# RWKV preparation: decay and a tiles alternating on row halves, value gate partials on column groups, bonus summed behind the decode vectors

### What is the reference?

```python
w = -jax.nn.softplus(-(p['w0'][l] + jnp.tanh(wd) @ p['w_decay_up'][l]).astype(f32)) - 0.5
decay = jnp.exp(-jnp.exp(w))
if l == 0:
    v_first = vc
else:
    vgate = jax.nn.sigmoid(p['v0'][l - 1] + (vc @ p['w_v_down'][l - 1]) @ p['w_v_up'][l - 1])
    vc = vc + (v_first - vc) * vgate
a = jax.nn.sigmoid((p['a0'][l] + ad @ p['w_a_up'][l]).astype(f32))
kk = kk / jnp.maximum(jnp.sqrt(jnp.sum(kk * kk, axis=-1, keepdims=True)), 1e-12)
kc = kc.astype(f32) * (1.0 + (a - 1.0) * p['k_a'][l].astype(f32))
...
bonus = jnp.sum(r_h * k_h * p['r_k'][l], axis=-1)   # per head and token, later times v_h
```

### What does the change do?

Decay and a tiles of the same channels are issued alternately, decay on rows 0 to 63 and a on rows 64 to 127, each in banks of its own. The value gate's first step writes its four partial products to four column groups of 32 instead of summing them in one; the next step's weight is loaded four times (three more DMAs), and its contraction over 128 rows adds the partials. The decode vectors' matmuls go ahead of the bonus sums, and VectorE copies the bonus at the end of the stage.

```diff
@@ -1542,7 +1542,7 @@
             prev_rows = y_raw[0:DEC, 8 * T:8 * T + RT * P]
             w_up2 = ring[1][:, 0:512]
             w_g1, w_g2 = ring[1][:, 512:1024], ring[1][0:32, 1024:1536]
-            w_vu = ring[1][0:32, 1536:2048]
+            w_vu = ring[1][:, 1536:2048]
             w_vd = at(ring[1], 2048, HP, 32)
             with nc.Block() as block:
                 @block.sync
@@ -1627,12 +1627,18 @@
             work = at(x_raw, 0, HP, T)
             ds_ = at(ring[0], 0, DEC, HP, DC)
             decay_rate = -math.exp(-0.5)
+
+            def up_bank(ct, x):
+
+                return (2 + x) if ct % 2 == 0 else (1 - x)
+
             with nc.Block() as block:
                 @block.sync
                 def _(sp):
                     sp.dma_start(w_up2[0:64, :], L("w_decay_up")).then_inc(loaded, 16)
                     sp.dma_start(w_up2[64:128, :], L("w_a_up")).then_inc(loaded, 16)
-                    sp.dma_start(w_vu, a["w_v_up"][0]).then_inc(loaded, 16)
+                    for k in range(HP):
+                        sp.dma_start(w_vu[32 * k:32 * (k + 1), :], a["w_v_up"][0]).then_inc(loaded, 16)
                     sp.dma_start(w_vd, a["w_v_down"][0].rearrange("(k p) n -> p k n", p=P)).then_inc(loaded, 16)
                     sp.wait_ge(prev_turned, 1)
                     sp.dma_start(y3.rearrange("p k t -> p (k t)"), v_spill).then_inc(v_first_loaded, 16)
@@ -1653,7 +1659,7 @@
                     for g in range(2):
                         for b in range(DEC):
                             sp.dma_start(ds_[g * 64:(g + 1) * 64, b], sr[g, :, b]).then_inc(states_loaded, 16)
-                    sp.wait_ge(loaded, c["loaded"].base + 96)
+                    sp.wait_ge(loaded, c["loaded"].base + 144)
                     sp.wait_ge(stored, c["stored"].next(32))
 
 
@@ -1684,17 +1690,25 @@
                                    k_[:, hp, half * TH:(half + 1) * TH])
                     t.then_inc(up_made, 1)
 
-                    def up_tile(n, lhs, rows_, rhs, ct):
+                    def up_tile(n, lhs, rhs, ct):
                         for half in range(2):
-                            t = mm(pair(n)[half], lhs[rows_, ct * P:(ct + 1) * P], rhs[rows_, half * TH:(half + 1) * TH])
+                            t = mm(pair(n)[half], lhs[:, ct * P:(ct + 1) * P], rhs[:, half * TH:(half + 1) * TH])
                         t.then_inc(up_made, 1)
 
-                    pe.wait_ge(loaded, c["loaded"].base + 96)
+                    pe.wait_ge(loaded, c["loaded"].base + 144)
                     pe.wait_ge(rows_copied, 3)
-                    for n in range(1, 9):
-                        if n >= 2:
-                            pe.wait_ge(up_read, n - 1)
-                        up_tile(n, w_up2, slice(0, 64) if n < 5 else slice(64, 128), wdad, (n - 1) % 4)
+                    for ct in range(HP):
+                        if ct:
+                            pe.wait_ge(up_read, (1, 2, 4)[ct - 1])
+                        for half in range(2):
+                            for x in range(2):
+                                rows_ = slice(64 * x, 64 * (x + 1))
+                                if half == 0 and ct >= 2 and x:
+                                    pe.wait_ge(up_read, 2 * ct - 1)
+                                t = mm(pb[4 * half + up_bank(ct, x)][:, 0:TH], w_up2[rows_, ct * P:(ct + 1) * P],
+                                       wdad[rows_, half * TH:(half + 1) * TH])
+                                if half:
+                                    t.then_inc(up_made, 1)
 
                     pe.wait_ge(kk_factor, 1)
                     for ct in range(HP):
@@ -1710,27 +1724,25 @@
                     pe.wait_ge(kk_scaled, 3)
                     for half in range(2):
                         for k in range(HP):
-                            t = mm(pair(1)[half][0:32], w_vd[:, k, :], v_[:, k, half * TH:(half + 1) * TH],
-                                   start=(k == 0), stop=(k == HP - 1))
+                            t = mm(pair(1)[half][32 * k:32 * (k + 1)], w_vd[:, k, :], v_[:, k, half * TH:(half + 1) * TH])
                     t.then_inc(up_made, 1)
                     pe.wait_ge(kk_scaled, 4)
                     for ct in range(HP):
                         pe.wait_ge(up_read, 10 + max(0, ct - 1))
-                        up_tile(ct, w_vu, slice(0, 32), vdn, ct)
-
-                    pe.wait_ge(dve_for_pe, c["pe_from_dve"].next())
-                    for m in range(5):
-                        r = P if m < MT else DEC
-                        for hp in range(HP):
-                            t = mm(pb[5][0:r, m * 8 + hp * 2:m * 8 + hp * 2 + 2], y3[:, hp, m * P:m * P + r], C("pair"))
-                    t.then_inc(pe_for_dve, 1)
-                    pe.wait_ge(dve_for_pe, c["pe_from_dve"].next())
+                        up_tile(ct, w_vu, vdn, ct)
+
+                    pe.wait_ge(dve_for_pe, c["pe_from_dve"].next(2))
                     for n in range(5):
                         for hp in range(HP):
                             for g in range(2):
                                 gs, c0 = slice(g * 64, (g + 1) * 64), n % 2 * 256 + hp * DC
                                 t = mm(pb[n // 2][32 * g:32 * (g + 1), c0:c0 + DC], dvec[gs, n, hp, :], ident[gs, gs])
                     t.then_inc(pe_for_act, 1)
+                    for m in range(5):
+                        r = P if m < MT else DEC
+                        for hp in range(HP):
+                            t = mm(pb[5][0:r, m * 8 + hp * 2:m * 8 + hp * 2 + 2], y3[:, hp, m * P:m * P + r], C("pair"))
+                    t.then_inc(pe_for_dve, 1)
 
                 @block.scalar
                 def _(s):
@@ -1761,11 +1773,9 @@
                     tile(0, 0, kn, ACT.Sqrt)
                     S.sem_inc(act_for_dve, 1)
                     for n in range(1, 9):
-                        ct = (n - 1) % 4
-                        tile(n, n % 2, (z0 if n < 5 else z1)[:, ct], ACT.Sigmoid, name=PR("w0" if n < 5 else "a0")[:, ct:ct + 1])
-                        if n in (4, 8):
-                            S.sem_inc(act_for_dve, 1)
-
+                        ct, x = (n - 1) // 2, (n - 1) % 2
+                        tile(n, up_bank(ct, x), (z0, z1)[x][:, ct], ACT.Sigmoid, name=PR(("w0", "a0")[x])[:, ct:ct + 1])
+                    S.sem_inc(act_for_dve, 2)
 
                     s.wait_ge(dve_for_act, c["act_from_dve"].next())
                     for ct in range(HP):
@@ -1773,7 +1783,7 @@
                     ac(t_)
                     S.sem_inc(act_for_dve, 1)
                     
-                    tile(9, 1, vdn, ACT.Copy, rows_=32)
+                    tile(9, 1, vdn, ACT.Copy)
                     s.wait_ge(dve_for_act, c["act_from_dve"].next())
                     for ct in range(HP):
                         tile(10 + ct, ct % 2, z2[:, ct], ACT.Sigmoid, name=PR("v0")[:, ct:ct + 1])
@@ -1886,9 +1896,6 @@
                     V.sem_inc(dve_for_pe, 1)
                     dv(V.scalar_tensor_tensor(z2, kk, -1.0, z0, mult, mult))
                     V.sem_inc(dve_for_act, 1)
-                    v.wait_ge(pe_for_dve, c["dve_from_pe"].next())
-                    V.tensor_copy(bonus[:, 0:MT], at(pb[5], 0, MT, HC))
-                    dv(V.tensor_copy(bonus[0:DEC, MT], pb[5][0:DEC, MT * 8:MT * 8 + 8]))
                     v.wait_ge(act_for_dve, c["dve_from_act"].next())
                     V.tensor_tensor(z1, z1, z0, mult)
                     dv(V.tensor_tensor(k_, k_, z0, mult))
@@ -1900,7 +1907,10 @@
                         v.wait_ge(act_for_dve, c["dve_from_act"].next())
                         dv(V.tensor_tensor(tokv[1][:, nn], at(pb[i], 0, 2, 256)[0:64, 0:nn.stop - nn.start],
                                            tokv[0][:, nn].bitcast(F32), sub))
-            c["loaded"].skip(96)
+                    v.wait_ge(pe_for_dve, c["dve_from_pe"].next())
+                    V.tensor_copy(bonus[:, 0:MT], at(pb[5], 0, MT, HC))
+                    dv(V.tensor_copy(bonus[0:DEC, MT], pb[5][0:DEC, MT * 8:MT * 8 + 8]))
+            c["loaded"].skip(144)
 
             ytok = at(x_raw, 0, 5, 512)
             vtok = at(arena, 15600, 5, 512)
```

### Where does the old version spend its time?

One profiled execution on the slowest core, in us unless ns is written; L12 is line 12 of the kernel. 1 busy time (PEld: TensorE's weight loads), 2 busy tenths in 40 slices (PEclk: granted clock), 3 DMA queues, 4 the chain that ended last, 5 costly groups with the idle time before them and its releaser, 6 DMA issues. The chain is left out here.

```text
span 3092.7 us, 53427 instructions
## 1 busy us (share of the span) xinstructions
PE 2704.7 (87%) x22862; PEld 2389.3 (77%) x22862; DVE 1464.7 (47%) x2073; ACT 820.6 (27%) x1218; POOL 162.0 (5%) x102
## 2 busy tenths in 40 slices
PE   5988888997698898999969879888967979799997
PEld 3777775886588698999958768567946859799997
DVE  3344346434655665334351541744366566633443
ACT  1221214223311323333222111332241114333331
POOL 0011110300000000000000210112000000000000
PEclk9997999996599799999979879999956989899999
DMA  6222345721000341222341330656010015322232
GB/s 257 98 59 58 113 134 185 228 72 52 14 3 3 126 177 66 98 82 83 137 148 35 86 120 23 219 183 200 16 52 15 3 44 178 110 83 82 83 110 109
DMA packets 216310, 305.16 MB, mean 99 GB/s; under 512 B 28021, under 2 KB 97191, under 8 KB 214786
## 3 DMA queue, kind: packets, MB, share of 16 engines
q1 hardware_dynamic: 216066, 301.67, 29.0%
HBM read 266.49 MB, written 35.14 MB: 98 GB/s over the span
## 5 line engine op out<-in xcount | busy, mean ns | idle before, releaser
L379 PE MATMUL pb<-h_high,f_high 128*128 128x260 f32 x1984 | 401.5, 284 | 4.9 <-DVEq L2619 4.9
L379 PE MATMUL pb<-h_low,f_high 128*128 128x260 f32 x1984 | 398.6, 282 | 0.0
L379 PE MATMUL pb<-h_high,f_low 128*128 128x260 f32 x1920 | 387.7, 283 | 0.0
L554 DVE TENSOR_TENSOR w_low<-ring,w_high 128x2048 fp32r<-128x2048 f32 x66 | 151.3, 2293 | 405.7 <-ACT w_high L546 404.3
L379 PEld LDWEIGHTS pb<-h_high,f_high 128*128 128x128 f32 x1984 | 306.5, 188 | 5.3 <-issue 5.3
L379 PEld LDWEIGHTS pb<-h_low,f_high 128*128 128x128 f32 x1984 | 307.6, 189 | 0.0
L554 DVE TENSOR_TENSOR f_low<-ring,f_high 128x2048 fp32r<-128x2048 f32 x60 | 137.6, 2293 | 339.1 <-ACT h_high L548 214.2
L379 PEld LDWEIGHTS pb<-h_high,f_low 128*128 128x128 f32 x1920 | 294.5, 188 | 0.0
L757 POOL TENSOR_TENSOR g_low<-yT,g_high 128x512 fp32r<-128x512 f32 x96 | 159.9, 1670 | 1978.0 <-ACT g_high L753 1978.0
L379 PE MATMUL pb<-w_high,h_high 128*128 128x512 f32 x560 | 224.9, 402 | 20.9 <-DVEq L558 11.7
L379 PE MATMUL pb<-w_low,h_high 128*128 128x512 f32 x560 | 224.2, 400 | 0.0
(11 more groups left out here) (362 smaller groups left out, 4620.2 us busy)
## 6 DMA issues: line engine op xcount, KB each, us to landing
ring<-in_w_ff_dram SPq DMA_DIRECT2D x32, 2048.0 KB, 7.8
ring<-in_w_in_dram SPq DMA_DIRECT2D x20, 2048.0 KB, 9.1
ring<-in_w_ada_dram SPq DMA_DIRECT2D x18, 2048.0 KB, 8.1
yT<-in_w_in_dram SPq DMA_DIRECT2D x96, 256.0 KB, 3.6
arena<-in_w_ada_dram SPq DMA_DIRECT2D x9, 2048.0 KB
gate_spill_dram<-yT SPq DMA_DIRECT2D x48, 260.0 KB, 4.0
arena<-gate_spill_dram SPq DMA_DIRECT2D x12, 1040.0 KB, 5.4
arena<-in_cache_k_diff_dram SPq DMA_DIRECT2D x32, 256.0 KB, 3.1
```

The costliest lines, as they stand in the source:

```text
L379: return PE.matmul(out, lhsT, rhs, start=start, stop=stop, skip_group_check=True)
L554: t = V.tensor_tensor(ws[n % 2][1], ring[slot][:, u * 2048:(u + 1) * 2048], ws[n % 2][0].bitcast(F32), sub)
```

### How long did it take before?

| what | value |
|---|---|
| time, median of 3 runs | 3102.15 us (3101.63 to 3105.66) |
| span of the profiled execution | 3092.7 us |
| PE / DVE / ACT busy | 2704.7 us (87%) / 1464.7 us (47%) / 820.6 us (27%) |
| the changed stage, layers 1 and 2 | about 726 to 806 us and 2244 to 2323 us |
| granted clock, 2256.5 to 2271.2 us (decay and a tiles) | 0.50 |
| granted clock, 2286.3 to 2289.3 and 2289.3 to 2298.0 us (value gate) | 0.51 and 0.89 |
| granted clock, 772 to 780 us (value gate, layer 1) | 0.71 |
| DMA after the stage's weights and first values | idle from about 2252 us, first tile at 2256.6 us |

### What did the forecast say?

One stage per layer, about 80 us, was taken to be bound by waits among VectorE, ScalarE and TensorE, each ending on whichever came last. Gains 9.4 + 6.5 + 4 = 20 us gave 3082 us, 8 in 10 within 3075 to 3089.

### Faster or slower?

Faster: a run takes 0.61% less time than it did.

The changed kernel takes 3079.77 us (median of 5 runs, 3072.93 to 3082.22) against 3102.15 us (5 runs, 3088.91 to 3109.15). The ratio is 0.9939, with a 95% interval from 0.9921 to 0.9956: faster by some 19 us.

What follows compares the result with a forecast made beforehand.

Steps and rivals of the forecast that it cites:

- Decay and a: Matmuls on row halves overlap, TensorE drops from 13.8 to about 7.3 us, last sigmoid 4.7 us earlier; two layers 9.4 us.
- the floor at ScalarE: In decay and a, ScalarE sets the pace at 8 x 0.9 us once TensorE drops to about 7.3 us.
- Value gate: First step falls from 5.09 or more to 1.96 us; gain at least 4.6, at most 13, taken as 6.5 us for both layers.
- 0.9 and 3.7 us: Value gate's gain in the two layers if its four later tiles stay at clock 0.50, 1.73 us each; 4.6 us at least.
- Rows of the second step: Value gate's four later tiles stay at 1.73 us each at clock 0.50, or reach ScalarE's 0.9 us if it rises.
- Bonus: Decode vectors first, bonus copied at the end: VectorE's 4.3 us wait becomes about 2 us; gain 4 us for both layers.
- The extra loads: Three more loads cost the queue about 1.7 us of issue, inside the slack ahead of the first tile.

### Why was the prediction right?

I had forecast 3082 us, 20 us less, and 3079.8 us was measured, at a ratio of 0.9939 (0.9921 to 0.9956). The main cause is that VectorE, whose instructions follow one another through the whole stage, waits less at three places. In the second layer its waits fell from 10.53 to 5.95 us behind the decay and a tiles, from 5.18 to 3.50 us at the value gate and from 4.32 to 2.10 us at the bonus. For both layers the traces show 9.15, 6.32 and 4.45 us less around these places, 19.9 of the 21.6 us by which the two spans differ.

- **Decay and a: 9.4 us forecast, 9.15 measured.** The step was that matmuls on the two row halves overlap, as those on four column groups did in the trace before, so that TensorE's 13.8 us fall below ScalarE's 8 x 0.9 us. The trace agrees: ScalarE ran 16 activations without a gap in 7.63 us. The overlap shows at the low clock too, where 14 passes took 3.90 us in place of 6.0. The Trainium skill, TensorE: Matmul & The Clock Gate, Part 3, says that matmuls on different row groups of the array run concurrently; these 14 passes in 3.90 us agree. That the whole gain belongs to the alternation was wrong: with the old order (four decay tiles, then four a tiles) over four pairs of banks in place of two, the stretch from VectorE's last shift of v to its key scaling took 18.93 us, against 20.63 before and 16.05 after. So alternation brings 2.88 us of a layer's 4.58, and 1.7 us come without it: 1.2 us from an overlap at the one change of row half, and the rest, as far as the traces show, from banks that let TensorE run ahead.
- **What limits next.** I had put the floor at ScalarE, and it is there: TensorE now waits for ScalarE between tiles. The Trainium skill, TensorEngine Tiling (Array Packing), PSUM Bottleneck, warns that packing speeds up TensorE but not the emptying of PSUM, which may then set the pace; the 7.63 us without a gap agree.
- **Value gate: 6.5 us forecast, 6.32 measured.** The total holds, its steps less well. I counted 0.9 and 3.7 us for the case that the second step's tiles (512 channels out of the 32) stay at the low clock; it was 1.68 and 4.64 us, since the clock rose to 1.00 after 4 to 5 us of these tiles in both layers. That the total came so close is in part luck: it hangs on where the clock rose in the one trace before, whose two layers took 25.80 and 22.95 us here with the same code, and with the rest of the change in place the gate's part was worth only 3.7 us for both layers. What I had left out is that the shorter first step moves the rise of the clock. With the gate alone put back to its summed form the first step's result was copied out 3.6 us later in the first layer, but the granted clock was 0.91 in the second step, which took 5.97 us in place of 7.7. So about half of the column groups' gain was given back.
- **Rows of the second step.** I took the contraction over 128 rows for no slower than over 32, without a reason from the clock. With 32 rows, three partial products left out, the clock stayed at 0.50 and the step took 9.0 us in both layers, in place of 7.7 and 7.8.
- **Bonus: 4 us forecast, 4.45 measured.** The size was right, and so was the wait: VectorE no longer stands 4.3 us for the sums, and 2.1 us for ScalarE's exponential take their place. But I ascribed part of it to the decode vectors going first on TensorE. With VectorE's copy moved and TensorE's order put back, the stretch from VectorE's bonus product to the next stage's first activation took 17.65 us, just as after, against 19.88 before; beside the moved copy the order brings nothing.
- **The extra loads** cost no time, as I had said of their 1.7 us of issue: the last of the stage's weights was issued at 2234.9 us, and the first decay tile started at 2241.1 us, right behind ScalarE's third row copy as before.

Open: kernels with only part of the change were timed up to 8 us away from what their stage accounts for, since the stretches around it, where nothing differs, vary (1445 to 1457 us between the two stages). The shares above rest on distances within the stage and not on the timed ratios of the parts. Around decay and a and around the bonus they repeat within 0.1 us where the code is the same. At the value gate they don't: with its first step summed, the stretch from the key scaling to the use of the gate took from 22.95 to 25.80 us, with the column groups 20.96 to 21.5 us.

### What carries over to other kernels?

Where two families of small matmuls use half the rows each, try issuing them alternately and in banks of their own, and look for the engine that empties PSUM as the next limit. A shorter burst on TensorE can leave the next burst at the low clock, as the gate's first step did here, so count the matmuls behind a shortened one at both levels. An engine that copies a result out early for later use may be standing for it: move the copy to where nothing waits behind it before you change the producer's order.

### What did the runs show of the hardware?

Two things I had not expected. With the same 260 columns and the same number of passes, the granted clock went from 0.50 to 1.00 after 4 to 5 us of the four gate tiles when these were contracted over 128 rows, and stayed at 0.50 for their 7.3 us of TensorE work when they were contracted over 32, in both layers of one execution each. And one single change from rows 0 to 63 to rows 64 to 127, at a granted clock of 0.50, shortened a sequence of 32 passes by 1.2 us, almost three passes of 0.43 us.
